# Expert weights in runs of two units, differences written over a ring of ten landing slots

### What is the reference?

```python
def swiglu(h, w_gate, w_up, w_down):
    return (jax.nn.silu(h @ w_gate) * (h @ w_up)) @ w_down

def moe_swiglu(h, router, w_gate, w_up, w_down):
    logits = (t @ router).astype(jnp.float32)
    top_v, top_i = lax.top_k(logits, TOP_K)        # TOP_K = 2 of 8
    w = jax.nn.softmax(top_v, axis=-1)
    combine = jnp.sum(jax.nn.one_hot(top_i, N_EXPERTS) * w[..., None], axis=1)
    for e in range(N_EXPERTS):
        out = out + combine[:, e:e + 1] * swiglu(t, w_gate[e], w_up[e], w_down[e])
    return out
```

### What was edited?

- Units go in runs of two: light, light, heavy, heavy, in the loads and in TensorE's order. Transposes, and the places up to which ScalarE and VectorE run ahead, are set anew for this order, among them the order of the last differences on VectorE.
- The ring has ten slots. It takes the room of `raw`, `wlo` and the first slot of `whi` of the earlier stages. One slot position is passed over after every 14 units, so that 84 units make nine full turns.
- The difference of a heavy unit is written over the unit in its ring slot (`lows` lies on `ring`). A slot is loaded again only when TensorE has used it, heavy or light.
- Two pairs are written out ahead of the loop, which then runs once less.

```diff
-RING, SPLIT = 7, 3
+RING, SPLIT, RUN = 10, 3, 2
+SKIP = 14

+def turns(steps):
+    for b in range(0, len(steps), RUN):
+        for job in (1, 0):
+            for n in steps[b:b + RUN]:
+                yield job, n

-        for n in steps:
-            for job in (1, 0):
+        for job, n in turns(steps):

+def slot(i):
+    return (i + i // SKIP) % RING
+
+def last_in_slot(i):
+    return max(j for j in range(i - PAIR_UNITS, i) if slot(j % PAIR_UNITS) == slot(i))
+
+def freed(q):
+    return HEAVY[q - SPLIT] + 1 - (PAIR_UNITS if q < SPLIT else 0)

-OPENING = Group(0)
-LOOPS, LOOPS_MAX = BOTH - 2, E - 2
+OPENING, SECOND = Group(0), Group(0, 1)
+LOOPS, LOOPS_MAX = BOTH - 3, E - 3

             ring = sb("ring", [P, RING, UK * CW], where=w3)
+        with ExitStack() as w4:
+            lows = sb("lows", [P, RING, UK * CW], F32R, where=w4)
         raw = sb("raw", [P, RR, UK * CW])
+        wlo = sb("wlo", [P, LR, UK * CW], F32R)
         whi = sb("whi", [P, HR, UK * CW], F32R)
-        wlo = sb("wlo", [P, LR, UK * CW], F32R)

-                        if before % 2:
-                            sp.wait_ge(lo_done, group.split(before // 2))
-                        else:
-                            sp.wait_ge(used, group.units(before + 1))
+                        sp.wait_ge(used, group.units(last_in_slot(i) + 1))

                     dve.wait_ge(hi_done, group.split(q))
-                    dve.wait_ge(used, N_MOE if group is OPENING and q < SPLIT else group.units(i - 2 * SPLIT + 1))
-                    nc.vector.tensor_tensor(wlo[:, q % SPLIT], ring[:, i % RING], whi[:, 1 + q % SPLIT].bitcast(F32),
-                                            ALU.subtract).then_inc(lo_done, 1)
+                    nc.vector.tensor_tensor(lows[:, slot(i)], ring[:, slot(i)],
+                                            whi[:, 1 + q % SPLIT].bitcast(F32), ALU.subtract).then_inc(lo_done, 1)

-                    for n in range(PAIR_U[p]):
-                        half_unit(group, "G", 1, p, n)
-                        half_unit(group, "G", 0, p, n)
+                    for job, n in turns(range(PAIR_U[p])):
+                        half_unit(group, "G", job, p, n)
...
-                        down_unit(group, 1, p - 1, 2)
-                        down_unit(group, 0, p - 1, 2)
-                        light_transposes(group, p)
-                        down_unit(group, 1, p - 1, 3)
-                        act_transposes(group, p)
-                        down_unit(group, 0, p - 1, 3)
+                        for job, n in turns(range(2, 4)):
+                            down_unit(group, job, p - 1, n)
+                            if n == 3 and job == 1:
+                                light_transposes(group, p)
+                            if n == 2 and job == 0:
+                                act_transposes(group, p)

-                        ahead = 2 if p < PAIRS - 1 else 1
-                        lo_to(unit("D", 1, p - 1, 3) + ahead, group)
+                        lo_to(unit("D", 1, p - 1, 3) + 2, group)
                         act_T_lo(group, p)

-            pair(OPENING, Group(0, 1))
+            pair(OPENING, SECOND)
+            pair(SECOND, Group(0, 2))
...
-                pair(Group(n, 1), Group(n, 2))
-            last = Group(loops, 1)
+                pair(Group(n, 2), Group(n, 3))
+            last = Group(loops, 2)
```

More of the change, by code:

```diff
@@ L51 @@
 PAIR_UNITS = 2 * FFN_UNITS
-RING, SPLIT = 7, 3
-assert PAIR_UNITS % RING == 0 and FFN_UNITS % SPLIT == 0
+RING, SPLIT, RUN = 10, 3, 2
+SKIP = 14
+TURNS = (PAIR_UNITS + PAIR_UNITS // SKIP) // RING
+assert TURNS * RING == PAIR_UNITS + PAIR_UNITS // SKIP and FFN_UNITS % SPLIT == 0
 F32 = mybir.dt.float32
@@ L88, in stage @@
         row, col = (p * 2 * UK, 0) if kind == "D" else (0, p * 2 * CW)
-        for n in steps:
-            for job in (1, 0):
-                place[kind, job, p, n] = len(units)
-                units.append((job, "GUD".index(kind), row + n * tiles, col, width))
+        for job, n in turns(steps):
+            place[kind, job, p, n] = len(units)
+            units.append((job, "GUD".index(kind), row + n * tiles, col, width))
     for p in range(PAIRS):
@@ L103, in pair_table @@
     assert len(units) == PAIR_UNITS == len(place)
-    assert all(unit[0] == 1 - i % 2 for i, unit in enumerate(units))
     return units, place
 TABLE, PLACE = pair_table()
+HEAVY = [i for i, unit in enumerate(TABLE) if unit[0] == 0]
 def at(count, per, i):
     return count if i is None else i * per + count
+def slot(i):
+    return (i + i // SKIP) % RING
+LANDED = [sum(slot(j) == slot(i) for j in range(i + 1)) for i in range(PAIR_UNITS)]
+PER_SLOT = [sum(slot(i) == s for i in range(PAIR_UNITS)) for s in range(RING)]
+def last_in_slot(i):
+    return max(j for j in range(i - PAIR_UNITS, i) if slot(j % PAIR_UNITS) == slot(i))
 class Group:
@@ L137, in landed @@
     def landed(self, i):
-        return at(16 * ((i + self.ahead * PAIR_UNITS) // RING + 1), 16 * PAIR_UNITS // RING, self.i)
+        per = PER_SLOT[slot(i)]
+        return at(16 * (LANDED[i] + self.ahead * per), 16 * per, self.i)
     def split(self, n):
         return at(N_MOE + self.ahead * FFN_UNITS + n, FFN_UNITS, self.i)
-OPENING = Group(0)
+def freed(q):
+    return HEAVY[q - SPLIT] + 1 - (PAIR_UNITS if q < SPLIT else 0)
+LIGHT_DONE = PLACE["D", 1, PAIRS - 1, PAIR_U[PAIRS - 1] - 1] + 1
+OPENING, SECOND = Group(0), Group(0, 1)
 BOTH = E // 2
-LOOPS, LOOPS_MAX = BOTH - 2, E - 2
+LOOPS, LOOPS_MAX = BOTH - 3, E - 3
 NC = 2 * E
@@ L397, in pair_loads @@
                         sp.wait_ge(used, N_MOE)
-                    before = i - RING
-                    if group is not OPENING or before >= 0:
-                        if before % 2:
-                            sp.wait_ge(lo_done, group.split(before // 2))
-                        else:
-                            sp.wait_ge(used, group.units(before + 1))
-                    sp.dma_start(ring[:, i % RING].rearrange("p (k n) -> p k n", k=tiles), src
-                                 ).then_inc(arrived[i % RING], 16)
+                    if group is not OPENING or last_in_slot(i) >= 0:
+                        sp.wait_ge(used, group.units(last_in_slot(i) + 1))
+                    sp.dma_start(ring[:, slot(i)].rearrange("p (k n) -> p k n", k=tiles), src
+                                 ).then_inc(arrived[slot(i)], 16)
             sp.wait_ge(listed, 1)
             pair_loads(OPENING)
+            pair_loads(SECOND)
             sp.wait_ge(counted, 1)
@@ L411, in _ @@
             with sp.Fori(0, loops) as n:
-                pair_loads(Group(n, 1))
-            pair_loads(Group(loops, 1))
+                pair_loads(Group(n, 2))
+            pair_loads(Group(loops, 2))
             for n in range(4):
@@ L482, in hi_to @@
                     return
[L483 to L487, removed]
+                while nxt[0] < FFN_UNITS and HEAVY[nxt[0]] <= n:
+                    q, i = nxt[0], HEAVY[nxt[0]]
+                    act.wait_ge(arrived[slot(i)], group.landed(i))
+                    act.wait_ge(used, N_MOE if group is OPENING and q < SPLIT else group.units(freed(q)))
+                    nc.scalar.activation(whi[:, 1 + q % SPLIT], ring[:, slot(i)], ACT.Copy).then_inc(hi_done, 1)
                     nxt[0] += 1
@@ L772, in gathered @@
                 nxt[0] = 0
-                hi_to(1, following)
+                hi_to(HEAVY[0], following)
                 gathered_lo(following)
@@ L780, in pair @@
                 if group is not OPENING:
-                    y_to_hi(1, group.units(-1), group.nth(0))
+                    y_to_hi(1, group.units(LIGHT_DONE - PAIR_UNITS), group.nth(0))
                     hi_to(5, group)
@@ L785, in pair @@
                     if p == 1:
-                        hi_to(unit("G", 1, 1, 0) + 3, group)
+                        hi_to(unit("G", 0, 1, 0) + 2, group)
                         act_T_hi(group, 0)
@@ L798, in pair @@
                         ahead = 3 if p < PAIRS - 1 else 2
+                        hi_to(unit("D", 1, p - 1, 3) + ahead, group)
+                        light_T_copy(group, p)
                         hi_to(unit("D", 0, p - 1, 2) + ahead, group)
-                        light_T_copy(group, p)
-                        hi_to(unit("D", 1, p - 1, 3) + ahead, group)
                         act_T_hi(group, p)
@@ L813, in _ @@
             nxt[0] = 0
-            hi_to(1, OPENING)
-            pair(OPENING, Group(0, 1))
+            hi_to(HEAVY[0], OPENING)
+            pair(OPENING, SECOND)
+            pair(SECOND, Group(0, 2))
             act.wait_ge(counted, 1)
@@ L818, in _ @@
             with act.Fori(0, loops) as n:
-                pair(Group(n, 1), Group(n, 2))
-            last = Group(loops, 1)
+                pair(Group(n, 2), Group(n, 3))
+            last = Group(loops, 2)
             pair(last, None)
-            y_to_hi(1, last.units(PAIR_UNITS - 1), last.nth(1))
```

(77 more changed lines are left out.)

### What does the profiler show before the change?

One profiled execution on the slowest core, in us unless ns is written; L12 is line 12 of the kernel. 1 busy time (PEld: TensorE's weight loads), 2 busy tenths in 40 slices (PEclk: granted clock), 3 DMA queues, 4 the chain that ended last, 5 costly groups with the idle time before them and its releaser, 6 DMA issues.

```text
span 1398.0 us, 16533 instructions
## 1 busy us (share of the span) xinstructions
PE 1369.0 (98%) x6427; PEld 928.7 (66%) x6427; DVE 737.5 (53%) x626; ACT 632.1 (45%) x574; POOL 28.9 (2%) x34
## 2 busy tenths in 40 slices
PE   7999999999999989999999999999999999999998
PEld 7978888888888865555565555565555556555555
DVE  6975544446733464554555554545545455455455
ACT  5855333444555345444444444444344445444443
POOL 2000000001200000000000000000000000000000
PEclk9999999999999999999999999999999999999999
DMA  9456555555440069999999999999999999999995
GB/s 335 166 178 229 180 181 186 196 190 163 149 141 1 15 253 409 412 415 415 399 414 398 365 413 413 407 399 393 362 404 413 406 410 397 374 387 414 414 399 245
DMA packets 127885, 434.83 MB, mean 311 GB/s; under 512 B 6960, under 2 KB 9120, under 8 KB 113472
## 3 DMA queue, kind: packets, MB, share of 16 engines
q1 hardware_dynamic: 127344, 433.11, 80.9%
q0 software_dynamic: 368, 0.63, 0.2%
q10 hardware_dynamic: 96, 0.03, 0.0%
HBM read 432.69 MB, written 1.05 MB: 310 GB/s over the span
## 4 chain that ended last, share of the span: by engine, by line
PE 82%; DMA 8%; ACT 4%; DVE 3%; issue 2%; DVEq 0%; SPq 0%; POOL 0%; ACTq 0%
PE ps L1320 18%; PE ps L1307 11%; PE ps L1308 9%; PE ps L838 9%; PE ps L1309 9%; PE ps L840 8%; PE ps L839 8%; DMA ring<-in_moe_w_gate_dram 5%; DVE wlo L1466 2%; DMA ring<-in_moe_w_down_dram 2%; ACT whi L487 2%; PE ps L1239 1%; PE ps L1230 1%; PE ps L1068 1%; DMA ring<-in_moe_w_up_dram 1%
## 5 line engine op out<-in xcount | busy, mean ns | idle before, releaser
L1466 DVE TENSOR_TENSOR wlo<-ring,whi 128x2048 fp32r<-128x2048 f32 x168 | 384.7, 2291 | 345.2 <-ACT whi L487 341.6
L487 ACT ACTIVATE whi<-ring 128x2048 fp32r<-128x2048 f32 x168 | 321.4, 1914 | 405.6 <-DMA ring<-in_moe_w_up_dram 153.4
L1320 PE MATMUL ps<-ring,xl 128*64 128x512 f32 (+1 forms) x1024 | 217.1, 550 | 2.3 <-issue 1.7
L1458 DVE TENSOR_TENSOR wlo<-raw,whi 128x2048 fp32r<-128x2048 f32 x73 | 166.5, 2288 | 73.5 <-PE ps L840 71.4
L1307 PE MATMUL ps<-whi,hT_hi 128*128 128x512 f32 x448 | 188.5, 421 | 8.4 <-DVE wlo L1466 7.7
L480 ACT ACTIVATE whi<-raw 128x2048 fp32r<-128x2048 f32 x73 | 139.4, 1916 | 84.8 <-PE ps L840 82.9
L1308 PE MATMUL ps<-wlo,hT_hi 128*128 128x512 f32 x448 | 177.1, 395 | 0.0
L1309 PE MATMUL ps<-whi,hT_lo 128*128 128x512 f32 x448 | 174.9, 390 | 0.0
L838 PE MATMUL ps<-whi,hT_hi 128*128 128x512 f32 x384 | 153.2, 399 | 2.4 <-DVE wlo L1458 1.4
L1307 PEld LDWEIGHTS ps<-whi,hT_hi 128*128 128x128 f32 x448 | 83.9, 187 | 105.8 <-issue 50.2
L840 PE MATMUL ps<-whi,hT_lo 128*128 128x512 f32 x384 | 149.7, 390 | 0.0
(11 more groups left out here) (312 smaller groups left out, 1328.0 us busy)
## 6 DMA issues: line engine op xcount, KB each, us to landing
ring<-in_moe_w_gate_dram SPq DMA_DIRECT2D x112, 1024.0 KB, 10.0
ring<-in_moe_w_up_dram SPq DMA_DIRECT2D x112, 1024.0 KB, 10.0
ring<-in_moe_w_down_dram SPq DMA_DIRECT2D x112, 1024.0 KB, 10.4
raw<-in_fox_w_in_dram SPq DMA_DIRECT2D x16, 1024.0 KB, 5.2
raw<-in_ffn_w_gate_dram SPq DMA_DIRECT2D x14, 1024.0 KB, 5.2
raw<-in_ffn_w_up_dram SPq DMA_DIRECT2D x14, 1024.0 KB, 5.1
raw<-in_ffn_w_down_dram SPq DMA_DIRECT2D x14, 1024.0 KB, 5.0
raw<-in_lru_w_in_dram SPq DMA_DIRECT2D x8, 1024.0 KB, 11.4
```

The costliest lines, as they stand in the source:

```text
L487: nc.scalar.activation(whi[:, 1 + q % SPLIT], ring[:, i % RING], ACT.Copy).then_inc(hi_done, 1)
L1320: ins = mm(ps[g * HD:(g + 1) * HD, bank, 0:half], src(k), ring[:, i % RING, cols], start=first and k == 0, stop=last and k == tiles - 1, s ...
L1458: nc.vector.tensor_tensor(wlo[:, m % LR], raw[:, m % RR], whi[:, m % HR].bitcast(F32), ALU.subtract).then_inc(lo_done, 1)
L1466: nc.vector.tensor_tensor(wlo[:, q % SPLIT], ring[:, i % RING], whi[:, 1 + q % SPLIT].bitcast(F32), ALU.subtract).then_inc(lo_done, 1)
```

### What were the times without the change?

| | |
|---|---|
| time, median of 3 runs | 1401.28 us (1400.53 to 1402.33) |
| profiled execution | 1400.06 us, span 1398.0 us |
| TensorE matmul busy | 1369.0 us, 98% of the span |
| VectorE / ScalarE busy | 737.5 us (53%) / 632.1 us (45%) |
| DMA | 434.83 MB, mean 311 GB/s; queue q1 80.9% of 16 engines |
| VectorE differences on ring units, L1466 | x168, 2291 ns each, 384.7 us |
| ScalarE copies of ring units, L487 | x168, 1914 ns each, 321.4 us |
| granted TensorE clock | 0.998 |

### What was predicted before the run?

The DMA was taken to bind steady stretches and TensorE those with gathers, transposes and scatters. Of 26 us of DMA pauses about three quarters, 19 us, would come off 1401.28 us, giving 1382 us, range 1373 to 1395.

### Faster or slower?

Faster: a run takes 1.3% less time than it did.

| | before | after |
|---|---|---|
| time, median of 4 runs | 1401.80 us (1400.53 to 1403.25) | 1384.36 us (1382.81 to 1385.05) |
| profiled span | 1398.0 us | 1383.3 us |
| TensorE matmul busy | 1369.0 us | 1335.4 us |

The ratio is 0.9874, 95% interval 0.9861 to 0.9887: faster by 1.3%, 17.4 us. (The kernel before has one run more here than ahead of the prediction, so its median is 1401.80 in place of 1401.28.)

The account below looks back on a forecast made before the run.

Parts of the forecast that it names:

- Two limits lie close together: Expert part: DMA lands two units in 5.1 us, TensorE needs 4.82 us; DMA binds steady stretches, TensorE those with gathers.
- Fewer changes between heavy and light matmuls save 18 us of TensorE's time, perhaps as much again on the other side: TensorE, expert part: 0.22 us for each of 84 changes avoided entering light units, 18 us; perhaps as much on the other side.
- TensorE's saving cannot pass the DMA: Expert part: at most the 26 us of DMA pauses can be had, giving 1375 us; about three quarters, 19 us, expected.
- The true gain in depth is one to two units: Load ring: ten slots give loads one to two units more lead, since heavy slots are held longer and slots skipped.
- The second pair written out is priced at zero: Ahead of the loop: writing out a second pair was expected to change the time by 0 us.
- The strongest way to the other side: Expert part: TensorE waits 0.5 us at 84 runs, held slots stop loads; gain lost plus 20 us, 1421 us; slower 0.07.

### Why was the prediction right, and where its steps were off?

The forecast was 1382 us (1373 to 1395), faster, most of it by taking away the pauses of the DMA. Measured: 1384.36 us, a gain of 17.4 us.

The main cause: the stream of expert weights, 336 units of 1 MB, pauses less at the pair boundaries. Against 414 GB/s the slices of the expert part had lost 26 us and now lose 11, and those 15 us are the 14.7 us by which the profiled span shrank (1398.0 to 1383.3 us). It took two things, and neither alone gets there. With the ten slots and alternating units (and two pairs written out) the kernel took 1392.4 us and TensorE was busy in all of 217 us of a window: bound by TensorE. With runs of two on the ring of before it took 1452.2 us, 52 us more than before. Together: 1384.4.

- *Two limits lie close together.* Shown. With the light units' loads halved, the kernel before went only from 1400.5 to 1387.8 us, and TensorE was busy 850.95 of 851 us; the changed kernel went from 1384.4 to 1357.3. So before, the DMA's pauses and TensorE's load each cost a little; now it is mostly the loads that hold the kernel, and they cost it 27 us.
- *Fewer changes between heavy and light matmuls save 18 us of TensorE's time, perhaps as much again on the other side.* Right, with both sides counting: TensorE's busy time fell by 33.6 us (1369.0 to 1335.4), 30.7 of them by the order alone (it was 1366.1 with ten slots and alternating units), and with the light units' loads halved in both the new order is 30.5 us faster than the old. Two heavy units in a row take 5.65 us where twice one took 5.88. The Trainium skill, "TensorEngine Tiling (Array Packing)", Key Properties, says that changing the tiling mode drains TensorE. The trace fits that: a light unit uses two column groups of 64 and a heavy one all 128, and half as many changes gave back 30.7/84, or some 0.4 us, for each run of two. But the heavy matmuls are also fp32r and the light ones float32, and no run tells the change of tiling from the change of type.
- *TensorE's saving cannot pass the DMA, so about three quarters of the 26 us come back.* Right in kind. In the profiled executions 14.7 us came back of the 26, and 11 us of shortfall stay; by the medians it was 17.4.
- *The true gain in depth is one to two units.* The step was not wrong but undervalued: with runs of two, depth is what makes the order usable. With eight slots in place of ten, all else the same, the kernel took 1400.4 us, nothing gained, because the DMA paused at the boundaries as before (334 and 343 GB/s slices). Two slots are worth 16 us here.
- *The second pair written out is priced at zero.* This is the step that failed. With that pair put back in the loop the kernel took 1387.5 us, about 3 us more. Where the loop went back for its second turn TensorE paused 2.96 us in place of 1.51, the granted clock behind that pause was 0.77 and 0.66 in two windows of 3 us in place of 1.00, and two light units took 5.35 us in place of 3.65; at the next boundary TensorE was 2.96 us later than in the changed kernel (1167.61 and 1164.65 us). The Trainium skill, "Runtime: NRT & Kernel Launch", Instruction fetch mechanics, says that a taken branch whose target lies outside the fetched window waits for its page. No row here shows such a wait on TensorE: it waited for gathered rows behind a heavy unit that was copied 1.15 us later, and in the kernel before with halved light loads, whose loop turns back as well, it was busy 850.95 of 851 us. Why that unit's load landed later stays open.
- *The strongest way to the other side: runs of two make TensorE wait about 0.5 us at each of 84 runs.* Only a small part of it came in the changed kernel. Its heavy matmuls on gathered rows waited 19.9 us for differences, where those of the kernel before waited 8.4; with the light units' loads halved it was 7.4, so most of it is time that the DMA sets. It came in full, and larger, with the old ring: 52 us more, with the load queue waiting 608 us for differences in place of 2 us. The mechanism was real; ten slots and the release by TensorE are what keeps it away. The order of the last differences on VectorE was not tried by itself.
- *A new wait, not foreseen.* At each pair boundary TensorE waits 1.5 us for the light pair's gathered rows (`xl`), 5.1 us in all, where the kernel before had 0.6. The kernel before had a light and a heavy unit between the gather and the next light unit; now only one heavy unit lies there. The order alone does not do it: VectorE adds up these rows behind the next pair's first heavy difference, ScalarE had waited 4.31 us for that unit's load, and with the light units' loads halved the wait was 0.6 us again.

Open: how the 8 us of the deeper ring without runs divide between depth and the written-out pair, whether seven slots, the wait for differences or the separate difference slots made the old ring so bad for runs of two, and how much of those 52 us was the clock: its mean there was 0.97 to 0.98 between 560 and 1366 us, which if TensorE had always been the limit would be 16 to 24 us (an estimate, 2 to 3% of 806 us).

### What carries over to other kernels?

When TensorE and the DMA are both busy for nearly the whole stretch, price a change by which of them the slices show pausing, and expect that relieving one hands the end to the other; a run with half the loads and the same matmuls shows how much is left. Grouping work by kind makes the taking of a ring uneven, so change the order and the depth together, and look at who ends the load queue's waits: a queue that waits for a unit not yet converted, and no longer for one already used, is about to stop in the steady stretch as well. At a boundary, look at what a pause of TensorE is followed by: here one of 2.96 us was followed by a lower clock and, some 60 us later, by fewer bytes (308 GB/s in place of 367), while after pauses of 1.5 us the clock stayed at 1.00.

### What did the runs show of the hardware?

- One core's loads from HBM held 411 to 414 GB/s over whole slices in the kernel before, the changed kernel and every variant with full loads but one; with runs of two on the old ring no slice passed 402. The Trainium skill, "DMA: Bandwidth & Descriptors", Specifications, puts the fabric's ceiling at 435 GB/s; the highest full slice here is 415, over 35 us.
- VectorE writes its difference over its own input at the pace of a separate output, 2291 ns for 128 x 2048 float32 either way.
- Each pair of changes taken away (heavy to light and back) gave back about 0.4 us of TensorE's time; an unbroken row of such matmuls keeps a pace of 0.227 us each (2.72 us for twelve).
- With runs of two on the old ring, where TensorE starved most (19 of 155 us idle), the mean granted clock was 0.97 to 0.98, and 1.00 or 0.99 in the others' same windows.
- With the second pair in the loop the granted clock fell behind a TensorE pause of 2.96 us, to 0.77 and 0.66 in the two windows of 3 us there, and 16 matmuls took 5.35 us in place of 3.65; behind a pause of 1.51 us at the same place it stayed at 1.00.
